# Attention: four places for the sparse branches' halves in the latent values' tile, products one item later, maxima and exponentials behind a step's first item

## The diff under test

From the fifth chunk of the sparse branches on (`moved`), the halves go to four places in `vm`, the tile of the latent attention's values, which by then is no longer read; the chunks before stay in the ring of three. The products of these chunks follow their turn by `LAG + 1` (four) items, and the copies of their groups and the backs are set one item later likewise. A copy of a high half into the four places waits for the products of the chunk four before it. In all of attention, the maximum and the exponential go ahead of a step's second item instead of its third.

```diff
+        moved = min(k for k in range(C) if at_of[k][0] == NL) + 4
+        lag_of = lambda k: LAG if k < moved else LAG + 1
...
-                due.append((len(items) - 1 + LAG + 3, at_of[k][0]))
+                due.append((len(items) - 1 + lag_of(k) + 3, at_of[k][0]))
...
-        valued_after = lambda x: x - LAG if x >= LAG and items[x - LAG][0] == "turn" else None
-        copied_after = [[g for g in range(len(groups)) if last_item[g] + LAG == x] for x in range(X)]
+        valued_at = {at_item["turn", k] + lag_of(k): at_item["turn", k] for k in range(C)}
+        assert len(valued_at) == C
+        valued_after = lambda x: valued_at.get(x)
+        copied_after = [[g for g in range(len(groups)) if last_item[g] + lag_of(last_chunk[g]) == x] for x in range(X)]
...
+            later = vm[:].rearrange("p t h d -> p (t h d)").rearrange("p (r z c) -> p r z c", r=4, z=2)
+            high_of = lambda k: eh[:, k % RING, :] if k < moved else later[:, (k - moved) % 4, 0, :]
+            low_of = lambda k: el[:, k % RING, :] if k < moved else later[:, (k - moved) % 4, 1, :]
+
+            freed_by = lambda k: k - RING + 1 if k < moved else first_chunk[NL] if k < moved + 4 else k - 3
...
-                            pe.matmul(out[:, g % 2, cols], value, eh[0:kw, r, j * P:z * P], start=first, stop=False, skip_group_check=True)
-                            mm = pe.matmul(out[0:HD, g % 2, cols], value[:, 0:HD], el[0:kw, r, j * P:z * P], start=False, stop=last, skip_group_check=True)
+                            pe.matmul(out[:, g % 2, cols], value, high_of(k)[0:kw, j * P:z * P], start=first, stop=False, skip_group_check=True)
+                            mm = pe.matmul(out[0:HD, g % 2, cols], value[:, 0:HD], low_of(k)[0:kw, j * P:z * P], start=False, stop=last, skip_group_check=True)
...
-                            act.wait_ge(s.valued, k - RING + 1)
-                        act.activation(eh[0:kw, k % RING, cols], ET[0:kw, nth[x] % 2, cols], ACT.Copy).then_inc(s.high_ready, 1)
+                            act.wait_ge(s.valued, freed_by(k))
+                        act.activation(high_of(k)[0:kw, cols], ET[0:kw, nth[x] % 2, cols], ACT.Copy).then_inc(s.high_ready, 1)
...
-                            if 1 <= n <= U and k == behind(n, 2):
+                            if 1 <= n <= U and k == behind(n, 1):
                                 exponent(n - 1)
...
-                        dve.tensor_tensor(el[0:kw, k % RING, cols], ET[0:kw, nth[x] % 2, cols], eh[0:kw, k % RING, cols].bitcast(F32),
+                        dve.tensor_tensor(low_of(k)[0:kw, cols], ET[0:kw, nth[x] % 2, cols], high_of(k)[0:kw, cols].bitcast(F32),
...
-                            if n < U and k == behind(n, 2):
+                            if n < U and k == behind(n, 1):
                                 maximum(n)
```

More of the change, by code:

```diff
@@ L2720, in values @@
                         b, tiles, heads = groups[g]
-                        kw, r = width_of(b), k % RING
+                        kw = width_of(b)
                         pe.wait_ge(s.low_ready, nth[x] + 1)
```

## What the kernel has to compute

```python
# mla: 4 heads, causal, blocks of 128 queries
s = jnp.einsum('bqhd,bkhd->bhqk', qi, k).astype(jnp.float32)
s = jnp.where(kpos[None, :] <= qpos[:, None], s, NEG_INF)
p = jax.nn.softmax(s, axis=-1).astype(v.dtype)
return jnp.einsum('bhqk,bkhd->bqhd', p, v)
...
# nsa: 4 heads, blocks of 128 queries; compressed, selected and window keys
p_c = jax.nn.softmax(s_c, axis=-1) * jnp.any(valid_c, axis=-1)[:, None].astype(f32)
o_c = jnp.einsum('bhqn,bnd->bqhd', p_c.astype(v_cmp.dtype), v_cmp)
...
p_s = jax.nn.softmax(s_s, axis=-1).astype(v_sel.dtype)
o_s = jnp.einsum('bhqk,bqkd->bqhd', p_s, v_sel)
...
p_w = jax.nn.softmax(s_w, axis=-1).astype(v_w.dtype)
o_w = jnp.einsum('bhqk,bkd->bqhd', p_w, v_w)
return gi[..., 0:1] * o_c + gi[..., 1:2] * o_s + gi[..., 2:3] * o_w
```

## Baseline

| | |
|---|---|
| time, median of 3 runs | 2830.21 us (2826.83 to 2832.01) |
| the profiled execution's own time, and its span | 2827.01 us, 2825.2 us |
| TensorE busy (matmul) | 2654.1 us (94%) |
| VectorE busy | 1894.0 us (67%) |
| ScalarE busy | 1285.3 us (45%) |
| mean granted TensorE clock, as a share of full speed | 0.981 |
| attention's chunks in the span | about 400 to 675 us and 1800 to 2065 us |

### Its profile

How to read it: one execution, slowest core, us unless ns; L and a number is a source line. 1 busy time by engine, 2 the same in 40 slices (tenths; PEclk the granted TensorE clock), 3 DMA queues, 4 the chain that set the end, 5 groups by cost and what they waited for, 6 DMA issues and landing times. The chain is left out here.

```text
span 2825.2 us, 39315 instructions
## 1 busy us (share of the span) xinstructions
PE 2654.1 (94%) x14644; PEld 2270.2 (80%) x14644; DVE 1894.0 (67%) x2993; ACT 1285.3 (45%) x2327; POOL 308.5 (11%) x304
## 2 busy tenths in 40 slices
PE   5999989888989999999999999897989899999997
PEld 5899868777868887888888998686878688878886
DVE  5654546576778776786856444566766877758778
ACT  3422236666355554433433222557643555543343
POOL 3121213111000000000012212221110000000000
PEclk9999999999999999999999999899999999999999
DMA  4223233102325545997621233330032355479865
GB/s 166 71 68 99 87 89 87 38 1 83 112 71 164 151 141 194 387 314 245 225 87 41 76 100 97 93 90 1 1 126 83 98 164 154 142 266 363 290 230 186
DMA packets 256563, 387.11 MB, mean 137 GB/s; under 512 B 40760, under 2 KB 129272, under 8 KB 256376
## 3 DMA queue, kind: packets, MB, share of 16 engines
q1 hardware_dynamic: 256376, 384.61, 42.0%
HBM read 287.73 MB, written 96.83 MB: 136 GB/s over the span
## 5 line engine op out<-in xcount | busy, mean ns | idle before, releaser
L2868 DVE TENSOR_TENSOR att_el<-att_ET,att_eh 128x512 fp32r<-128x512 f32 (+1 forms) x228 | 152.6, 671 | 118.4 <-ACT att_eh L2808 117.3
L636 POOL TENSOR_TENSOR norm_rstd<-norm_var,norm_power 128x1 f32<-128x1 f32 x32 | 28.9, 902 | 1468.0 <-DVE norm_var L616 1468.0
L2808 ACT ACTIVATE att_eh<-att_ET 128x512 fp32r<-128x512 f32 (+1 forms) x228 | 132.8, 583 | 122.1 <-PE att_out L2743 61.7
L1618 PE MATMUL mix_acc<-mix_whi,x_hi 128*128 128x256 f32 (+1 forms) x640 | 185.4, 290 | 0.0
L990 PE MATMUL dense_tr<-mlp_w,mlp_a 128*128 128x512 f32 x448 | 175.1, 391 | 6.0 <-DVE mlp_w L1294 6.0
L1620 PE MATMUL mix_acc<-mix_whi,x_lo 128*128 128x256 f32 (+1 forms) x640 | 180.0, 281 | 0.0
L1619 PE MATMUL mix_acc<-mix_wlo,x_hi 128*128 128x256 f32 (+1 forms) x640 | 179.9, 281 | 0.0
L2714 PE MATMUL att_ET<-ident,att_E 128*128 128x128 f32 (+1 forms) x880 | 141.2, 285 | 36.4 <-ACT att_E L2799 22.4
L991 PE MATMUL dense_tr<-mlp_w,mlp_a 128*128 128x512 f32 x448 | 174.4, 389 | 0.0
L992 PE MATMUL dense_tr<-mlp_w,mlp_a 128*128 128x512 f32 x448 | 174.3, 389 | 0.0
L990 PE MATMUL dense_acc<-mlp_w,mlp_a 128*128 128x512 f32 x448 | 174.3, 389 | 0.0
(11 more groups left out here) (431 smaller groups left out, 7802.6 us busy)
## 6 DMA issues: line engine op xcount, KB each, us to landing
mlp_w_raw<-w_mlp SPq DMA_DIRECT2D x124, 512.0 KB, 6.2
blocks<-h SPq DMA_DIRECT2D x32, 1792.0 KB, 8.7
mlp_a_raw<-blocks SPq DMA_DIRECT2D x72, 512.0 KB, 4.7
mlp_raw<-w_mlp SPq DMA_DIRECT2D x66, 512.0 KB, 6.0
ahead<-w_in SPq DMA_DIRECT2D x20, 1024.0 KB, 6.5
mlp_temp<-blocks SPq DMA_DIRECT2D x38, 512.0 KB, 4.7
residual<-h SPq DMA_DIRECT2D x32, 512.0 KB, 2.9
h<-residual SPq DMA_DIRECT2D x32, 512.0 KB, 6.8
```

The source lines that it names most:

```text
L1618: pe.matmul(out, xh, whi[b][:, k, 0:n], start=(k == 0), stop=False)
L2808: act.activation(eh[0:kw, k % RING, cols], ET[0:kw, nth[x] % 2, cols], ACT.Copy).then_inc(s.high_ready, 1)
L2868: dve.tensor_tensor(el[0:kw, k % RING, cols], ET[0:kw, nth[x] % 2, cols], eh[0:kw, k % RING, cols].bitcast(F32), ALU.subtract).then_inc(s. ...
```

## Forecast, written ahead of the run

TensorE was taken as the bound, with only its waits to save: per layer 1 us from places plus 3.5 us from order, less 1 us, so 7 us over two layers: 2830.2 to 2823 us, range 2808 to 2834.

## Timing with the edit

Change in run time: +0.33%.

The changed kernel takes 2837.77 us (median of 9 runs, 2834.79 to 2842.81) against 2829.15 us (9 runs, 2826.83 to 2833.05): a ratio of 1.0033, 95% interval 1.0024 to 1.0042. It is slower by 8.6 us, and 2823 us had been forecast.

A forecast was written before the change was run, and what follows sets the result against it.

The forecast's parts named there:

- I take 1 us off for the later write of each sum and halves that come later: In each layer, later-written sums and later halves were to cost 1 us, cutting the gain from 4.5 to 3.5 us.
- The list of waits that the prediction called complete: TensorE's waits, first layer, 540 to 672 us: 7.3 + 3.3 us for exponentials, 4.2 us for subtractions; 14.8 us in all.
- The gain of the earlier maxima and exponentials: In steps of three or more items, they fill idle time, saving about a third of 10.6 us, 3.5 us.
- the 7 us forecast for the whole change: Both layers together: a net gain of 3.5 us in each, taking 2830.2 to 2823 us.
- The latent part was taken as zero: In the latent part of attention only the earlier maxima and exponentials act; their gain was set at zero.
- The gain of the fourth place: TensorE's waits for subtractions freeing transposed tiles, each layer: a quarter goes, about 1 of 4.2 us.
- The reason given: With four places and four items, high-half copies mostly still need products issued just behind their turn; 14.3 us of waits before.
- Matrix work was taken to stay as it is: On TensorE, no matrix product is removed and matrix work stays unchanged; only its 14.8 us of waits could shrink.
- The strongest way to slower: A 1.08 us maximum ahead of a subtraction delays later turns: 11 us lost, 2834 to 2841 us; slower given 0.17.

## Review

### Why the prediction was wrong

The main cause of the measured outcome: the change sets the turns of the sparse groups' sums one item later, and in the new list a sum's turn falls behind the next chunk's turn. ScalarE's copy of the following sum has one place to go to and waits for that turn, and the chunk's high half is queued behind the copy, so the transposed tile comes free late and TensorE stands still for 1.5 to 2.8 us, three times in each layer. With a second place for the copied sum, and nothing else of the changed kernel touched, it took 2816.15 us in place of 2837.77; with the sums' turns back at six items behind, 2810.69 us. The second place thus gives back 21.6 of the 27.1 us that the later sums cost.

- *"I take 1 us off for the later write of each sum and halves that come later".* This is the step that failed: 1 us in each layer, 2 us in all, where putting the sums' turns back alone made the kernel 27.1 us faster. It priced the later sums as a delay at the end of a chain, and never looked at what waits for a sum's turn and what is queued behind that wait. TensorE's waits ahead of sums for subtractions rose from 3.3 to 12.4 us in each layer's sparse part. The list of waits that the prediction called complete left out this very row, 1.5 us in its stretch.
- *The gain of the earlier maxima and exponentials, forecast at 3.5 us in each layer by shorter waits for exponentials in the sparse part.* The waits did as forecast: between 540 and 672 us they fell by 3.7 us (10.6 to 6.9). The time did not come from there. With the order moved alone the kernel took 2822.19 us, a ratio of 0.9968, but its sparse parts were as long as before (158.2 and 156.6 us against 158.6 and 156.3). That this move alone gained about the 7 us forecast for the whole change is luck: the gain lay in the latent parts.
- *The latent part was taken as zero.* Only the order acts there, and it gained 4.7 and 3.2 us in the changed kernel, 4.6 and 4.3 us with the order alone.
- *The gain of the fourth place, forecast at 1 us in each layer.* Too small. With the places and the order, but products and sums at their old distance, the kernel took 2813.06 us, a ratio of 0.9938 where the order alone gave 0.9968, or about 8.5 us more gain. The reason given, that copies with products four items behind still wait for products, was right: in the first layer's sparse part these waits come to 3.3 us with the sums put back, and with the products at their old distance they are gone. The turns' waits for subtractions fell by 2.9 us (4.2 to 1.3) in the changed kernel.
- *Matrix work was taken to stay as it is.* The matmuls are the same in number, but in the two sparse parts TensorE was busy 14.7 us longer, at a granted clock of 0.93 and 0.91 in place of 0.97 and 0.99, while its waits grew by 5.1 us (45.2 to 50.3). With the second place for the sums, busy time was 7.3 us shorter than in the changed kernel; with the order alone it was 5.3 us longer than before.
- *The strongest way to slower named was the maximum ahead of a subtraction.* It did happen, with exponentials ahead of a high half: at the start of the sparse part four of them made a stall of 3.54 us out of 1.81, and two of them lengthened a stall behind the waiting copy from 1.49 to 2.84 us. But the kernel with the order alone has the first stall too and is faster; putting that one step back in the changed kernel left the time at 2838.79 us, and with the whole order put back it took 2842.92 us.

Open: how much of the low clock each single stall brings. The stall of 3.54 us stands in faster kernels too, whose sparse parts ran at granted clocks from 0.93 to 0.97; taking it away was tried only in kernels that kept the late sums. Open too is what the second place leaves, 2816.15 against 2810.69 us: TensorE's waits ahead of sums are 6.7 us in a sparse part there and 3.5 us with the sums put back, but the intervals of the two ratios (0.9932 to 0.9965 and 0.9913 to 0.9942) overlap.

### What to carry to other kernels

When a change shifts one kind of item in a list that several in-order engines share, look up for each shifted item who waits for it and what is queued behind that waiter: here a copy that waits for a sum's turn holds up an unrelated copy of halves. A single buffer between two engines (the copied sum) is harmless as long as its release stands early enough in the list, and costs as soon as it does not; here a second place, in a tile that lay idle, took most of that cost away. Test the parts of a combined change apart: here the order and the places gained about 17 us together, and the later sums gave all of it back and more. A saving read from waits is not yet time: the waits for exponentials shrank in the sparse part, and the time came in the latent part.

### What the runs showed of the hardware that was not expected

About three quarters of the loss in the sparse parts shows as busy time. In the changed kernel, first layer, five stretches of TensorE alone (stretch and length, PE busy and matmuls, granted clock, DMA share, GB/s):

```profile
520.00:530.00 10.00, 4.92 (x17) 0.61 0.00 0
530.00:540.00 10.00, 9.26 (x57) 0.88 0.00 0
540.00:550.00 10.00, 7.49 (x33) 0.63 0.01 2
...
560.00:570.00 10.00, 6.51 (x48) 1.00 0.00 0
570.00:580.00 10.00, 9.21 (x71) 1.00 0.01 2
```

The first holds the end of the 3.54 us stall, and TensorE was busy for half of it; in the third the engine stood still for 1.60 us (from just ahead of it on) and 1.11 us, both waits for exponentials. The clock goes between its two levels, 1.2 and 2.4 GHz, so a share of 0.61 to 0.63 is a stretch mostly at the lower one, and single products of the same shape take 0.41 us there and 0.28 us at full clock. The Trainium skill ("TensorE: Matmul & The Clock Gate", section "What's actually happening") says that the throttled state is the default and that activity releases it; the trace agrees, as the share rose to 0.88 in the second stretch, with TensorE busy for 9.26 of 10 us. But not every stall brings the clock down: the fourth stretch holds the 2.84 us stall and another wait of 1.40 us, and the clock is at 1.00 in it and in the stretch behind it. A stall of TensorE can thus cost more than its own length, and what follows it is to be read from the trace; which stall brings which fall of the clock was not shown.
